# A decoder step on one core: the first norm with tokens on partitions, and its loads in another order

## The chip, the cores and the metric

One core of a Trainium2 chip. The metric is the device time of one launch in microseconds (us). The kernel is written by hand in instruction streams: TensorE (PE in the profile, its weight loads PEld), VectorE (DVE), ScalarE (ACT), GpSimd (POOL) and SyncE (SP), which issues most DMAs. The engines meet only at semaphores.

## The reference, cut to what matters

One layer of a decoder runs for 256 prompt tokens and 8 x 8 sample tokens, 320 in all, of width 2048, in fp32:

```
h = rmsnorm(x) * ln1                       # over the 2048 channels of a token, eps 1e-6
xr, gr, q, k, v, qi, ki, wi, gm_r, gm_a = split(h @ w_in)
q, k = rope(rmsnorm(q)), rope(rmsnorm(k)); qi, ki = rope(qi), rope(ki)
... sparse attention, a linear recurrence, merge, out projection, mixture of experts, per-layer input
```

The change touches only the first line, what is loaded before it, and where two small computations stand that have nothing to do with it.

## The kernel before, in words

Activations lie with channels on partitions: 16 chunks of 128 channels, each 128x320 (tokens on the free axis). A projection is cut into units of 128 output columns. Each unit takes one weight tile of 1 MB and runs 48 matmuls: for each chunk k three products of high and low parts (high x high, low x high, high x low), so that reduced-precision matmuls give fp32 results. `parts_in[k]` holds a chunk's high and low part, `stage` those of a weight tile; ACT writes a high part (`high(t)`, L1876, two halves of 128x1024) and DVE the low part (`low(t)`, L2150, two halves). `RING = 2` raw weight slots and two stages: tile t+2 can be loaded once tile t is split (`tile_split`), and its high part starts once unit t is done. Units 0 to 14 are q (8), k (2), qi (4) and ki, each with a rope; then two units for v, then everything else.

The front, in order:

- SP issues: the first 576 KB of the constants (the identity lies at their end), three loads of the tokens (two of 1024 KB, one of 512 KB), the page table, 14 small vector and state loads, weights 0 and 1, the other constants, the gate weights. Then it waits for `xt_cp` (all raw chunks copied) and writes them out as `x_spill` for the residual, and issues weights 2, 3, ... as slots come free.
- PE waits for all tokens and the first constants. For each chunk it transposes three token tiles into one PSUM bank (L1563); DVE copies the bank to `x0` (L2088), ACT squares it (L1854), and PE adds the squares over the partitions by two steps behind, a matmul of 320 columns with all-ones weights (L1556, `sum_sq`).
- When the 16 sums are in, DVE copies the transposed vectors and states (L2090 to L2093), splits weight tile 0, and runs `normalise`: mean, 128x320 reciprocal (L2130), ACT's root (L1858), then for each chunk a scaling (L2133) and, two chunks behind, the low part (`input_low`, L2156); ACT writes the high part between (L1880).
- PE's unit 0 follows chunk by chunk (L1628).
- DVE then splits weight tile 1 and runs `page_row_numbers` (L2101 to L2106) and `decay_rate` (L2113 to L2125), a chain of some 25 operations on 128x8, each waiting for the one before, and only then takes up the loop over ropes: `lows(unit + 1)`, which is the split of weight tile t+2, then `rope(t)`. PE runs unit t, then the matmuls of rope t-1 (L1641, L1642).
- POOL waits for the row numbers, issues four gathers of index keys (L1483) and clears two buffers of 128x2048 and 128x512 (L1498, L1499).

Two lines carry what sets PE's start of a unit:

```
if k % 8 == 0: pe.wait_ge(tile_split, 2 * t + k // 8 + 1)
if u == 0:     pe.wait_ge(in_split, k + 1)
```

Of the kernel before, what the change touches and what calls it, by code (L numbers as in the profile page):

```python
# [7 lines left out]
ALU = mybir.AluOpType  # L8
# [7 lines left out]
P = 128  # L16
D = 2048
# [321 lines left out]
def build_program(nc, A, O):  # L339
# [21 lines left out]
    with ExitStack() as ctx:  # L361
# [63 lines left out]
        x0 = arena[:, top[0]:top[0] + KD * T].rearrange("p (k t) -> p k t", k=KD)  # L425
        qz = take(2 * NB * P).rearrange("p (j b r) -> p j b r", j=2, b=NB)
# [99 lines left out]
        ident = C("ident")  # L526

        def bank(b, n=512):
# [3 lines left out]
        consts_in, vecs_in, x_in, gates_in, router_in, ple_in = (sem(n) for n in (  # L532
            "consts_in", "vecs_in", "x_in", "gates_in", "router_in", "ple_in"))
# [4 lines left out]
        pages_in, rows_ready = sem("pages_in"), sem("page_rows_ready")  # L538
# [90 lines left out]
        def second_pe(pe, sum_sq):  # L629
# [12 lines left out]
            pe.wait_ge(var_ready, 2)  # L642
# [252 lines left out]
        def second_act(act, squares, root, input_high):  # L895
            router_square(act, KD - 1)
            turn_copy(act, 3, 0)
            act.wait_ge(var_ready, 2)
# [103 lines left out]
            for k in range(KD):  # L1002
                act.wait_ge(h_ready, KD + k + 1)
                input_high(k)
# [16 lines left out]
        def router_add(dve, k):  # L1021

            if k:
                dve.wait_ge(sq_ready, KD + k + 1)
                dve.wait_ge(ss_mm, KD + k)
                nc.vector.tensor_tensor(sq_sum[:, 0:T], sq_sum[:, 0:T], sq2[:, k % 2, :], ALU.add).then_inc(ss_mm, 1)
# [18 lines left out]
        def second_dve(dve, link, normalise, input_low):  # L1045
# [22 lines left out]
            dve.wait_ge(rstd_ready, 2)  # L1068
# [302 lines left out]
        def _(sp):  # L1371

            head = const_at["utri"][0]
            sp.dma_start(const[:, 0:head], A["consts"][:, 0:head]).then_inc(consts_in, 16)
            for tt in range(2):
                sp.dma_start(xtok[:, tt, :], A["x_prompt"][0, P * tt:P * (tt + 1), :]).then_inc(x_in, 16)
            sp.dma_start(xtok[0:NS, 2, :], A["x_sample"].rearrange("b t d -> (b t) d")).then_inc(x_in, 16)
            sp.dma_start(pages[:], A["page_table"].rearrange("(o b) g -> o (b g)", o=1).broadcast_to((P, NB * NPG))
                         ).then_inc(pages_in, 16)
            rows = [("ln1", V_LN1, 16), ("ln2", V_LN2, 16), ("ln3", V_LN3, 16), ("conv_b", V_CB, 8), ("b_a", V_BA, 8),  # L1380
                    ("b_x", V_BX, 8), ("lam", V_LAM, 8)]
            for name, at, n in rows:
                sp.dma_start(vec_raw[at:at + n, :], A[name][0].rearrange("(k p) -> k p", p=P)).then_inc(vecs_in, 16)
            sp.dma_start(vec_raw[V_CW:V_CW + 32, :],
                         A["conv_w"][0].rearrange("j (c p) -> (j c) p", p=P)).then_inc(vecs_in, 16)
            for name, at in (("q_norm", V_QN), ("k_norm", V_KN)):
                for hf in range(2):
                    sp.dma_start(vec_raw[at:at + 1, HD * hf:HD * (hf + 1)], A[name]).then_inc(vecs_in, 16)
            sp.dma_start(st_raw[0:24, :], A["state_conv"][0].rearrange("b j c -> (b j) c")).then_inc(vecs_in, 16)
            sp.dma_start(st_raw[24:32, :], A["state_h"][0]).then_inc(vecs_in, 16)  # L1390
# [33 lines left out]
            sp.wait_ge(xt_cp, KD)  # L1424
# [46 lines left out]
        def _(pool):  # L1471
# [15 lines left out]
            for p in range(4):  # L1487
                if p == 0:
                    pool.wait_ge(xt_cp, KD)
# [5 lines left out]
                if p == 1:  # L1495
                    pool.wait_ge(spill_out, 16)
                    pool.wait_ge(h_ready, KD)
# [50 lines left out]
        def _(pe):  # L1548
            mm = nc.tensor.matmul

            pe.wait_ge(consts_in, 16)
            pe.wait_ge(x_in, 48)

            def sum_sq(norm, k):
                pe.wait_ge(sq_ready, KD * norm + k + 1)
                mm(bank(1, T), C("ones"), (sq if norm == 0 else sq2)[:, k % 2, :], start=(k == 0),  # L1556
                   stop=(k == KD - 1)).then_inc(ss_mm, 1)

            for k in range(KD):
                if k >= 4:  # L1560
                    pe.wait_ge(xt_cp, k - 3)
                for tt, (t0, n) in enumerate(TILES):
                    last = nc.tensor.transpose(bank(4 + k % 4)[:, t0:t0 + n], xtok[0:n, tt, P * k:P * (k + 1)],  # L1563
                                               ident[0:n, 0:n])
                last.then_inc(xt_mm, 1)
                if k >= 2:
                    sum_sq(0, k - 2)

            pe.wait_ge(vecs_in, 16 * 14)
            nc.tensor.transpose(bank(2)[:, 0:NV], vec_raw[0:NV, :], ident[0:NV, 0:NV]).then_inc(pre_t, 1)  # L1570
            for c in range(CR):
                last = nc.tensor.transpose(bank(3)[:, 32 * c:32 * c + 32], st_raw[0:32, P * c:P * (c + 1)],
                                           ident[0:32, 0:32])
            last.then_inc(pre_t, 1)
            sum_sq(0, KD - 2)
            sum_sq(0, KD - 1)

            opened = set()

# [65 lines left out]
            pe.wait_ge(consts_in, 32)  # L1645
            for t in range(len(ropes)):
                unit(unit_at[ropes[t]])
                if t:
                    rope(t - 1)
# [834 lines left out]
```

## Time and profile before

| | |
|---|---|
| runs, us | 1894.15, 1895.68, 1900.68; median 1895.68 |
| profiled execution, span | 1900.4 us |
| PE busy | 1766.1 us, 93% of the span |
| DVE, ACT, POOL busy | 61%, 46%, 6% |
| DMA | 365.49 MB, mean 192 GB/s |
| mean granted TensorE clock | 0.961 |

The times of the runs do not say which of them was profiled; the slowest, 1900.68 us, is 0.3 us above the profiled span, and the median is 4.7 us below it. "Idle before" in the rows is how long an engine stood still ahead of a group, and the arrow says what released it. L numbers are lines of the kernel.

### The profile page before, as it was taken

To read this page: it belongs to the slowest core of one execution; us is meant where nothing else is said; L and a number is where in the kernel's file an instruction comes from. 1 tells how busy PE (TensorE), PEld (TensorE's weight loads), DVE (VectorE), ACT (ScalarE), POOL (GpSimd) and SP (SyncE) were. 2 spreads that over 40 slices of the span, in tenths; PEclk is the share of its full clock that TensorE was granted. 3 is DMA by queue.
4 is the path that set the end of the run, shared out by engine and by line. 5 is a ranking of instruction groups with operands and counts; after the bars stand their busy time and mean duration, and the time that the engine had idled before them with its cause. 6 is when DMAs were issued, how large, how long until landed. Compare 5 with 4: busy or idle time off the path is not lost.

```text
span 1900.4 us, 23168 instructions
## 1 busy us (share of the span) xinstructions
PE 1766.1 (93%) x9602; PEld 1503.6 (79%) x9602; DVE 1150.0 (61%) x1367; ACT 877.8 (46%) x980; POOL 118.4 (6%) x75
## 2 busy tenths in 40 slices
PE   5999888766999999999999999999999999996998
PEld 3899778655787878898699988888888888873998
DVE  3885646788882312332344377887887888884433
ACT  3342355535433434421123356676666666663322
POOL 0100002422320010000000000000000000000000
PEclk9999898877999999999999999999999999997999
DMA  7454333321444536357364568999998999994440
GB/s 227 112 133 124 106 87 87 94 86 67 125 125 133 177 114 208 97 155 269 115 168 133 178 222 287 358 364 302 341 336 291 339 342 349 339 310 127 119 117 28
DMA packets 385912, 365.49 MB, mean 192 GB/s; under 512 B 18389, under 2 KB 361477, under 8 KB 383689
## 3 DMA queue, kind: packets, MB, share of 16 engines
q1 hardware_dynamic: 381704, 345.07, 58.5%
q0 software_dynamic: 4096, 18.88, 2.8%
q8 instruction: 78, 1.28, 0.3%
q14 instruction: 34, 0.27, 0.0%
HBM read 353.19 MB, written 10.72 MB: 191 GB/s over the span
## 4 chain that ended last, share of the span: by engine, by line
PE 82%; DVE 11%; ACT 3%; issue 2%; DMA 1%; SPq 0%; POOL 0%; DVEq 0%; ACTq 0%
PE psum L1628 23%; PE psum L790 19%; PE psum L803 9%; PE psum L1615 7%; PE psum L865 6%; PE psum L752 2%; PE psum L1793 2%; PE psum L773 2%; PE psum L1815 2%; PE psum L1556 1%; PE psum L1790 1%; DVE weights_low L2150 1%; PE psum L858 1%; DVE arena L2294 1%; ACT weights_high L1876 1%
## 5 line engine op out<-in xcount | busy, mean ns | idle before, releaser
L1053 DVE TENSOR_TENSOR weights_low<-arena,weights_high 128x2048 fp32r<-128x2048 f32 x192 | 439.2, 2291 | 96.8 <-ACT weights_high L908 96.6
L1628 PE MATMUL psum<-input_high,weights_high 128*128 128x320 f32 x1264 | 411.1, 325 | 48.9 <-ACT arena L1939 24.9
L908 ACT ACTIVATE weights_high<-arena 128x2048 fp32r<-128x2048 f32 x192 | 367.5, 1915 | 107.2 <-PE psum L803 57.2
L1628 PE MATMUL psum<-input_low,weights_high 128*128 128x320 f32 x1264 | 399.6, 316 | 0.0
L1628 PE MATMUL psum<-input_high,weights_low 128*128 128x320 f32 x1264 | 399.0, 316 | 0.0
L1628 PEld LDWEIGHTS psum<-input_high,weights_high 128*128 128x128 f32 x1264 | 246.1, 195 | 66.2 <-ACT arena L1939 30.1
L1628 PEld LDWEIGHTS psum<-input_low,weights_high 128*128 128x128 f32 x1264 | 246.5, 195 | 1.1
L1628 PEld LDWEIGHTS psum<-input_high,weights_low 128*128 128x128 f32 x1264 | 245.8, 194 | 0.1
L790 PE MATMUL psum<-weights_high,gathered_high 128*128 128x512 f32 x512 | 212.8, 416 | 1.3 <-DVE weights_low L1053 1.3
L2150 DVE TENSOR_TENSOR weights_low<-arena,weights_high 128x1024 fp32r<-128x1024 f32 x128 | 150.7, 1219 | 103.2 <-ACT weights_high L1876 103.2
L1876 ACT ACTIVATE weights_high<-arena 128x1024 fp32r<-128x1024 f32 x162 | 161.9, 1050 | 100.6 <-PE psum L1628 62.4
L790 PE MATMUL psum<-weights_low,gathered_high 128*128 128x512 f32 x512 | 201.8, 394 | 0.0
L790 PE MATMUL psum<-weights_high,gathered_low 128*128 128x512 f32 x512 | 201.7, 394 | 0.0
L1615 PE MATMUL psum<-arena 128*128 128x320 f32 x512 | 139.8, 433 | 0.0
L1615 PEld LDWEIGHTS psum<-arena 128*128 128x128 f32 x512 | 96.4, 190 | 39.5 <-issue 0.7
L790 PEld LDWEIGHTS psum<-weights_high,gathered_high 128*128 128x128 f32 x512 | 96.2, 188 | 23.8 <-DVE weights_low L1053 1.7
L790 PEld LDWEIGHTS psum<-weights_high,gathered_low 128*128 128x128 f32 x512 | 96.1, 188 | 22.6
L790 PEld LDWEIGHTS psum<-weights_low,gathered_high 128*128 128x128 f32 x512 | 96.3, 188 | 22.0
L803 PE MATMUL psum<-weights_high,hidden_high 128*128 128x512 f32 x256 | 105.8, 413 | 1.8 <-DVE hidden_low L1220 1.8
L803 PE MATMUL psum<-weights_high,hidden_low 128*128 128x512 f32 x256 | 101.3, 396 | 0.0
L803 PE MATMUL psum<-weights_low,hidden_high 128*128 128x512 f32 x256 | 101.0, 395 | 0.0
L1510 POOL TENSOR_TENSOR weights_low<-arena,weights_high 128x1024 fp32r<-128x1024 f32 x34 | 82.8, 2455 | 233.4 <-ACT weights_high L1876 233.2
(325 smaller groups left out, 2309.2 us busy)
## 6 DMA issues: line engine op xcount, KB each, us to landing
arena<-in_w SPq DMA_DIRECT2D x384, 512.0 KB, 5.6
arena<-in_w_in SPq DMA_DIRECT2D x64, 1024.0 KB, 5.7
arena<-in_w_out SPq DMA_DIRECT2D x16, 1024.0 KB, 6.0
arena<-in_w_ple_gate SPq DMA_DIRECT2D x16, 1024.0 KB, 6.5
arena<-in_w_br_rnn SPq DMA_DIRECT2D x8, 1024.0 KB, 5.4
arena<-in_w_br_attn SPq DMA_DIRECT2D x8, 1024.0 KB, 5.3
branch_spill<-arena SPq DMA_DIRECT2D x14, 320.0 KB, 6.3
arena<-branch_spill SPq DMA_DIRECT2D x1, 4480.0 KB, 16.5
```

The costliest lines, as they stand in the source:

```text
L752: last = mm(to[:, P * a:P * (a + 1)], htok[:, tt, P * k:P * (k + 1)], S[:, tt, :], start=(tt == 0), stop=(tt == 2))
L773: mm(to, out_chunk(d), ST[:, g % 2, :], start=True, stop=True).then_inc(main["sc_mm"], 1)
L790: last = mm(bank(e % 2), x[:, c:c + P], y[:, 512 * k:512 * (k + 1)], start=(q == 0 and k == 0 and n == 0), stop=(q == 3 and k == 3 and n = ...
L803: last = mm(bank(4 + n), x[:, P * k:P * (k + 1)], y[:, 512 * n:512 * (n + 1)], start=(e % EPG == 0 and k == 0 and a == 0), stop=(e % EPG = ...
L865: last = mm(bank(j % 2, T), x[:, P * k:P * (k + 1)], y[:], start=(k == 0 and n == 0), stop=(k == KD - 1 and n == 2))
L908: nc.scalar.activation(stage[m % STG][0][:], mslots[m % MRING], ACT.Identity).then_inc(s["high"], 1)
L1053: v.tensor_tensor(lo[:], mslots[m % MRING], hi[:].bitcast(F32), ALU.subtract).then_inc(s["split"], 1)
L1510: nc.gpsimd.tensor_tensor(lo[:, c], raw[:, c], hi[:, c].bitcast(F32), ALU.subtract).then_inc(tile_split, 1)
L1615: last = mm(acc[:, 0:T], w[:, k, :], (rnnT if kind == "brr" else qT)[:, k, :], start=(k == 0), stop=(k == 7))
L1628: last = mm(acc[0:m, 0:T], x[:, P * k:P * k + m], y[:], start=(k == 0 and n == 0), stop=(k == KD - 1 and n == 2))
L1876: nc.scalar.activation(stage[t % 2][0][:, c], slots[n % RING][:, c], ACT.Identity).then_inc(tile_high, 1)
L2150: v.tensor_tensor(lo[:, c], raw[:, c], hi[:, c].bitcast(F32), ALU.subtract).then_inc(tile_split, 1)
```

## The change

- **Loads.** SP issues the identity alone (64 KB), token tile 0, tile 1, the samples, weight 0, the 14 vector loads, weight 1, the constants in two pieces, the page table. The tokens have two semaphores: identity and tile 0, tile 1 and samples.
- **Raw transposes by token tile.** PE transposes one tile's 16 chunks at a time, four into one bank. ACT copies tiles 0 and 2 to `x0`, DVE tile 1: 12 copies in place of 16. They serve only the residual.
- **Sums of squares by row.** The 16 squares on ACT, the 16 sums on PE (32 matmul records) and the 128x320 reciprocal and root go. Per token tile one instruction squares and sums along the free axis (DVE for tile 0 and the samples, ACT for tile 1), and mean, root and reciprocal are 128x1 operations.
- **Scaled tokens, transposed again.** ACT (tiles 0 and 1) and DVE (samples) write the tokens times their root into `xn`. PE transposes `xn` chunk by chunk, 48 transposes more, four chunks ahead of unit 0. ACT writes the high part from PSUM with the norm's weight as scale, DVE the low part in one instruction from PSUM.
- **Order on DVE and ACT.** Weight tile 0 is split as before ahead of the first low part, tile 1 behind the last. `page_row_numbers` moves behind rope 10, `decay_rate` behind rope 11.

```diff
-            sp.dma_start(const[:, 0:head], A["consts"][:, 0:head]).then_inc(consts_in, 16)
+            sp.dma_start(ident, A["consts"][:, at_ident:past_ident]).then_inc(x_in[0], 16)
             for tt in range(2):
-                sp.dma_start(xtok[:, tt, :], ...).then_inc(x_in, 16)
-            sp.dma_start(xtok[0:NS, 2, :], ...).then_inc(x_in, 16)
+                sp.dma_start(xtok[:, tt, :], ...).then_inc(x_in[min(tt, 1)], 16)
+            sp.dma_start(xtok[0:NS, 2, :], ...).then_inc(x_in[1], 16)
...
-            for n in range(RING):
-                weight(n)
-            sp.dma_start(const[:, head:], A["consts"][:, head:]).then_inc(consts_in, 16)
+            weight(0)
+            vectors()
+            weight(1)
+            sp.dma_start(const[:, 0:at_ident], ...).then_inc(consts_in, 16)
+            sp.dma_start(const[:, past_ident:], ...).then_inc(consts_in, 16)
+            sp.dma_start(pages[:], ...).then_inc(consts_in, 16)
... PE
+            for tt, (t0, n) in enumerate(TILES):
+                pe.wait_ge(x_in[min(tt, 1)], 32)
+                if tt == 2:
+                    pe.wait_ge(xt_cp, 8)
+                for q in range(4):
+                    for a in range(4):
+                        k = 4 * q + a
+                        last = nc.tensor.transpose(bank(raw_bank(tt, q))[:, n * a:n * (a + 1)], xtok[0:n, tt, P * k:P * (k + 1)],
+                                                   ident[0:n, 0:n])
+                    last.then_inc(xt_mm, 1)
...
+            def scaled(k):
+                if k == 0:
+                    pe.wait_ge(h_ready, 3)
+                if k >= 6:
+                    pe.wait_ge(in_split, k - 5)
+                elif k == 2:
+                    pe.wait_ge(xt_cp, 12)
+                for tt, (t0, n) in enumerate(TILES):
+                    last = nc.tensor.transpose(bank(scaled_bank(k))[:, t0:t0 + n], xn[0:n, tt, P * k:P * (k + 1)],
+                                               ident[0:n, 0:n])
+                last.then_inc(ss_mm, 1)
...
+            AHEAD = 4
+            for k in range(AHEAD):
+                scaled(k)
+            for k in range(KD):
+                if k + AHEAD < KD:
+                    scaled(k + AHEAD)
+                unit(0, range(k, k + 1))
+            pe.wait_ge(pre_cp, 2)
+            pe.wait_ge(consts_in, 48)
... ACT
+            raw_copy(0)
+            x_root(0)
+            act.wait_ge(x_in[1], 32)
+            nc.scalar.activation(xn[:, 1, :], xtok[:, 1, :], ACT.Square, accum_out=x_sums[:, 1:2]).then_inc(sq_ready, 1)
+            x_scale(0)
+            x_root(1)
+            x_scale(1)
+            raw_copy(2)
+            x_root(2)
...
+            high(0)
+            act.wait_ge(pre_cp, 2)
+            for k in range(KD):
+                act.wait_ge(ss_mm, k + 1)
+                nc.scalar.activation(parts_in[k][0][:], bank(scaled_bank(k), T), ACT.Identity,
+                                     scale=vec[:, V_LN1 + k:V_LN1 + k + 1]).then_inc(in_high, 1)
+            for t in split_before[0][1:]:
+                high(t)
... DVE
+            x_square(0)
+            x_variance(0, 1)
+            x_inverse(0)
+            for q in range(4):
+                dve.wait_ge(xt_mm, 4 + q + 1)
+                v.tensor_copy(x0[:, 4 * q:4 * q + 4, P:2 * P], ...).then_inc(xt_cp, 1)
+            x_square(2)
+            x_variance(1, 3)
+            x_inverse(1)
+            x_variance(2, 3)
+            x_inverse(2)
+            dve.wait_ge(var_ready, 7)
+            v.tensor_scalar(xn[0:NS, 2, :], xtok[0:NS, 2, :], x_rstds[0:NS, 2:3], None, ALU.mult).then_inc(h_ready, 1)
...
             low(0)
-            normalise(0, x0, V_LN1, G, lambda k: input_low(0, k))
+            for k in range(KD):
+                dve.wait_ge(in_high, k + 1)
+                hi, lo = parts_in[k]
+                v.scalar_tensor_tensor(out=lo[:], in0=bank(scaled_bank(k), T), scalar=vec[:, V_LN1 + k:V_LN1 + k + 1],
+                                       in1=hi[:].bitcast(F32), op0=ALU.mult, op1=ALU.subtract).then_inc(in_split, 1)
             low(1)
-            page_row_numbers()
-            decay_rate()
...
             for t in range(len(ropes)):
                 lows(unit_at[ropes[t]] + 1)
                 rope(t)
+                if t == 10:
+                    page_row_numbers()
+                if t == 11:
+                    decay_rate()
```

`x_square(tt)` waits for its tokens and is one instruction (`scalar_tensor_tensor`, x * 1.0 * x, with an accumulator); `x_variance` and `x_inverse` are 128x1 operations; `x_root` is ACT's root of 128x1; `x_scale` is one ACT instruction on 128x2048 with the root's inverse as scale; `raw_copy(tt)` copies four banks. Tile 2 has 64 rows.

## Rows read from the trace of the kernel before

**Rows 1.** The page: the chain that ended last, by engine.

```profile
PE 82%; DVE 11%; ACT 3%; issue 2%; DMA 1%; SPq 0%; POOL 0%; DVEq 0%; ACTq 0%
```

**Rows 2.** Chain in order of time, 0 to 75 us: start, us, what.

```profile
2.14 10.20 DMA arena<-in_x_sample
...
16.61 0.72 PE psum L1563 x3
...
28.41 0.42 PE psum L1563 x3
...
61.29 0.08 DVE arena L2113
...
65.82 2.94 DVE arena L2122
```

**Rows 3.** Timeline, 36 to 84 us: start, us, engine, line, operation, [idle before <-releaser].

```profile
36.65 0.28 DVE L2090 COPY arena<-psum 128x114 f32<-128x114 f32 x1 [0.34 <-PE psum L1570]
...
37.33 0.42 DVE L2093 COPY arena<-psum 128x256 f32<-128x256 f32 x1 [0.20 <-PE psum L1572]
...
46.10 0.61 PE L1628 MATMUL psum<-input_high,weights_high 128*128 128x320 f32 x1 [7.61 <-DVE input_low L2156]
...
66.42 1.83 POOL L1498 MEMSET arena<- 128x2048 f32 x1
...
70.63 0.39 PE L1628 MATMUL psum<-input_high,weights_high 128*128 128x320 f32 x1 [3.05 <-DVE weights_low L2150]
...
80.11 0.55 PE L1628 MATMUL psum<-input_high,weights_high 128*128 128x320 f32 x1
```

**Rows 4.** DMAs: x tiles at L1376, issue to landing; first constants.

```profile
DMA to landing us min/median/max: 5.8/7.0/8.1
...
arena<-in_consts SPq DMA_DIRECT2D x1, 576.0 KB, 3.8
```

**Rows 5.** DVE groups by form: busy, mean ns of one, idle before.

```profile
L2150 DVE TENSOR_TENSOR weights_low<-arena,weights_high 128x1024 fp32r<-128x1024 f32 x128 | 150.7, 1219 | 103.2 <-ACT weights_high L1876 103.2
...
L2133 DVE SCALAR_TENSOR_TENSOR arena<-arena 128x320 f32<-128x320 f32 x32 | 17.1, 545 | 1.1 <-ACT arena L1858 1.1
...
L1195 DVE TENSOR_TENSOR gathered_low<-psum,gathered_high 128x512 fp32r<-128x512 f32 x16 | 10.8, 683 | 1.1 <-ACT gathered_high L949 1.1
...
L2345 DVE TENSOR_SCALAR arena<-arena 128x1088 f32<-128x1088 f32 x8 | 6.3, 786 | 0.3
...
L2246 DVE SCALAR_TENSOR_TENSOR arena<-psum,arena 128x2048 f32<-128x2048 f32 x1 | 2.3, 2291 | 4.9 <-PE psum L1683 4.9
```

**Rows 6.** ACT groups by form, same columns.

```profile
L908 ACT ACTIVATE weights_high<-arena 128x2048 fp32r<-128x2048 f32 x192 | 367.5, 1915 | 107.2 <-PE psum L803 57.2 <-PE psum L790 49.9
...
L1906 ACT ACTIVATE arena<-psum,arena 128x320 f32<-128x320 f32 x10 | 5.3, 527 | 23.1 <-PE psum L1628 23.1
...
L1907 ACT ACTIVATE arena<-psum 128x320 f32<-128x320 f32 x10 | 4.3, 428 | 0.0
```

**Rows 7.** Chain in order of time, 0 to 300 us: units 2 and 14; transposes.

```profile
70.63 8.81 PE psum L1628 x48
...
168.20 7.03 PE psum L1628 x48
...
222.40 1.85 PE psum L1701 x8
```

**Rows 8.** Timeline of DVE at rope 11.

```profile
161.60 0.49 DVE L2188 TENSOR_TENSOR arena<-arena 128x320 f32<-128x320 f32 x1
162.01 2.35 DVE L2150 TENSOR_TENSOR weights_low<-arena,weights_high 128x1024 fp32r<-128x1024 f32 x2
```

**Rows 9.** Stretches: PE, PEld, DVE, ACT, POOL busy (count), granted clock, DMA share, GB/s.

```profile
72.00:74.40 2.40, 2.40 (x11) 2.40 (x11) 2.37 (x3) 0.16 (x1) 0.00 (x0) 0.50 0.65 164
...
222.00:225.40 3.40, 3.40 (x16) 2.83 (x15) 1.49 (x3) 1.70 (x4) 0.88 (x1) 0.51 0.18 38
225.40:228.80 3.40, 3.40 (x24) 2.93 (x24) 0.68 (x1) 1.69 (x2) 1.19 (x2) 1.00 1.13 321
```

More of the change, by code:

```diff
@@ L1378, in _ @@
[L1378 to L1390, printed above, removed]
+                sp.dma_start(xtok[:, tt, :], A["x_prompt"][0, P * tt:P * (tt + 1), :]).then_inc(x_in[min(tt, 1)], 16)
@@ L1549, in _ @@
             mm = nc.tensor.matmul
-            pe.wait_ge(consts_in, 16)
-            pe.wait_ge(x_in, 48)
             def sum_sq(norm, k):
[L1555 to L1567, printed above, removed]
+                pe.wait_ge(sq_ready, 3 + KD * (norm - 1) + k + 1)
@@ L1853, in squares @@
                     act.wait_ge(ss_mm, KD * norm + k - 1)
-                nc.scalar.activation((sq if norm == 0 else sq2)[:, k % 2, :], src, ACT.Square).then_inc(sq_ready, 1)
+                nc.scalar.activation(sq2[:, k % 2, :], src, ACT.Square).then_inc(sq_ready, 1)
             def root(norm):
-                act.wait_ge(var_ready, norm + 1)
+                act.wait_ge(var_ready, 7 + norm)
                 nc.scalar.activation(rstd[:], rstd[:], ACT.Sqrt).then_inc(rstd_ready, 1)
-            for k in range(KD):
-                act.wait_ge(xt_cp, k + 1)
-                squares(0, k, x0[:, k, :])
@@ new lines, in x_root, with x_scale @@
+            def x_root(tt):
+                act.wait_ge(var_ready, 2 * tt + 2)
+                nc.scalar.activation(x_roots[0:rows(tt), tt:tt + 1], x_roots[0:rows(tt), tt:tt + 1], ACT.Sqrt
+                                     ).then_inc(rstd_ready, 1)
+            def x_scale(tt):
+                act.wait_ge(var_ready, 2 * tt + 3)
+                nc.scalar.activation(xn[:, tt, :], xtok[:, tt, :], ACT.Identity, scale=x_rstds[:, tt:tt + 1]
+                                     ).then_inc(h_ready, 1)
@@ new lines, in _, with decay @@
+            act.wait_ge(var_ready, 1)
+            nc.scalar.activation(m8[:, 0:1], m8[:, 0:1], ACT.Sqrt)
+            raw_copy(0)
[7 more added lines that the diff above has]
+            x_root(2)
+            def decay():
+                act.wait_ge(lam_dve, 1)
+                link(nc.scalar.activation(spt[:, 1, :], spt[:, 0, :], ACT.Abs))
+                nc.scalar.activation(spt[:, 1, :], spt[:, 1, :], ACT.Exp, scale=-1.0).then_inc(lam_act, 1)
@@ L1977, in _ @@
                     rope_root(t - 1)
+                if t == 11:
+                    decay()
             for i in range(2):
@@ new lines, in x_variance, with x_inverse @@
+            def x_variance(tt, seen):
+                n = rows(tt)
+                dve.wait_ge(sq_ready, seen)
+                v.tensor_scalar(x_roots[0:n, tt:tt + 1], x_sums[0:n, tt:tt + 1], 1.0 / D, EPS, ALU.mult, ALU.add
+                                ).then_inc(var_ready, 1)
+            def x_inverse(tt):
+                n = rows(tt)
+                dve.wait_ge(rstd_ready, tt + 1)
+                v.reciprocal(x_rstds[0:n, tt:tt + 1], x_roots[0:n, tt:tt + 1]).then_inc(var_ready, 1)
```

109 lines of the change are left out of this document (67 added, 42 removed).

## The prediction, made before the result was known

> **What bounds the kernel now.** I read the page's chain by engine first: PE holds 82% of it, DVE 11%, DMA 1% [rows 1]. So time taken from PE's work, or from a place where PE stands still, moves the end, as long as what follows is triggered by PE's progress. After the front it is: a weight is loaded when its slot is split, and a tile's high part starts when a unit ends, so a front that ends earlier shifts the rest.
>
> Then the chain and the timeline of the front. PE's first unit starts at 46.10 us, and PE had stood still for 7.61 us [rows 3]. What lies before it is the samples' load, landed at 2.14 + 10.20 = 12.34 [rows 2]; 16 rounds of transposes and square sums until about 37; weight tile 0's split and the norm. Then PE waits again, 3.05 us ahead of unit 2 at 70.63, because `page_row_numbers` and `decay_rate` stand on DVE ahead of weight tile 2's split [rows 3]. One of their operations, on 8 elements, took 2.94 us [rows 2], while POOL cleared a buffer at 66.42 [rows 3]. Unit 2 itself took 8.81 us where unit 14, with as many matmuls, took 7.03 [rows 7]: the granted clock was 0.50, the 1.2 GHz level, in 72.0 to 74.4, right after PE's idle time [rows 9]. Unit 3 starts at 80.11 [rows 3]; from there units follow each other at PE's pace. So I rebuild the new front on the same clock of time up to unit 3's start.
>
> **The change part by part.**
>
> *Loads.* Token tile 0 landed 5.8 us after its issue at 1.19, so at 7.0; the 576 KB of constants ahead of it at 4.55 [rows 4]. Tile 0's 1024 KB thus took 2.45 us. With 64 KB ahead in place of 576 KB it lands some 1.2 us earlier, at 5.8. Tile 1 landed at 1.66 + 8.1 = 9.8 and the samples at 12.34 [rows 2, 4]. Moved up by 1.2 they come at 11.1; if the samples' last part flows like tile 0, 1.2 us behind tile 1's 8.6, at 9.8. I take 10.3, and 9.8 to 12.3 as ends. SP's queue holds the same transfers (and one more) ahead of `x_spill`; the last weight that a unit waits for, weight 1, is needed at 40 here. Vectors now wait behind weight 0; they have until 18.
>
> *Raw transposes.* Three cost PE 0.72 us in the chain at first and 0.42 later [rows 2]. At the first price 16 cost 3.84: tile 0 from 5.8 to 9.7, tile 1 from 10.3 to 14.1. ACT's copies of tile 0 follow; DVE's last copy of tile 1, 128x512 at 0.68 [rows 5], ends at 14.9. DVE's square of tile 0 (5.8 to 8.1) and ACT's of tile 1 (about 10.8 to 13) lie beside PE's work, and so does ACT's scaling of tile 0.
>
> *The chain of roots.* What follows is serial, because DVE's queue has the samples' square behind tile 1's copies, and tile 1's mean behind that. Square of the samples, as 128x2048 with two inputs, 2.29 [rows 5], to 17.2; mean, ACT's root, inverse: three operations on 128x1. No row here shows one alone in such a chain; the small copies at 36.65 and 37.33 took 0.28 and 0.42 [rows 3], and I take 0.25 each with its semaphore, to 17.9. ACT scales tile 1: 1.92 for 128x2048, and 0.10 more for a scale that is a column, which is L1906 against L1907 [rows 6]: to 20.0. Then it copies the samples' four banks, below 0.43 each [rows 6], to 21.5, and only then takes the samples' root; root and inverse 0.5, to 22.0. DVE scales the samples: 0.79 for 1088 [rows 5], so 1.5 by proportion, and 2.29 if it runs like two inputs. I take 1.4: the scaled tokens are ready at 23.4. This wait is PE's: `scaled(0)`, and behind it unit 0, stand in its queue.
>
> *To the first matmul.* DVE still has the vector and state copies, 36.65 to 37.75 or 1.1 us in the rows [rows 3], to 24.5; the split of weight tile 0, two halves of 1.2 [rows 5], to 26.9; the first low part, 0.55 [rows 5], to 27.4. Meanwhile PE transposes five chunks (3.6 us) from 23.4 and is done at 27.0. Unit 0 starts at 27.5, against 46.1.
>
> *Unit 0.* Gone are the 32 records of square sums, the 128x320 reciprocal and the pass of scaling; added are 48 transposes, of which 11 chunks stand between unit 0's products. DVE now needs 0.55 per chunk and ACT 0.53, so PE is the later one. At the higher clock a chunk's three matmuls are 7.03/16 = 0.44 [rows 7] and its transposes 0.42 [rows 2]; at the lower one 2.40 us hold nine whole ones (11 records, the two at the edges cut) [rows 9], so 0.80 for three, and the transposes 0.72. So 16 x 0.44 + 11 x 0.42 = 11.7 if the clock is high, 20.7 if low throughout. PE stands still for some 5 us before `scaled(0)`, so I count a low start. Unit 2's fall cost 8.81 - 7.03 = 1.8 [rows 7]; with transposes between, I take 2.1. Unit 0 ends at 41.3.
>
> *Unit 1 to 3.* Weight tile 1 is split behind the last low part; ACT's high half starts at about 39, so unit 1 starts at 41.7. Unit 2 has no wait now: units 1 and 2 at 7.03 each and a rope's two matmuls at 0.83 (unit 2's start, 8.81 and 0.83 make rows 3's 80.11 within 0.2) put unit 3 at 57.5. Gain up to here: 80.1 - 57.5 = 22.6.
>
> *The moved chains.* Row numbers (1 us) behind rope 10 are covered; the gathers then start some 95 us later, near 156 on the old clock, and the transposes of their keys stand around 222 [rows 7], long after. `decay_rate` stands behind rope 11, which ended at 162.0, and ahead of weight tile 14's split [rows 8]. That split's first half would be done at 163.2 and is needed at 168.2, where unit 14 starts [rows 7]: 5.0 us of cover. The chain began at 61.29 [rows 2] and ended one half split, 1.22 [rows 5], ahead of PE's start at 70.63 [rows 3], so near 69.3: 8.0 us. Of that 2.94 less some 0.2 was the stall beside POOL [rows 2]: 5.3 clean, so 0.3 beyond its cover. The four gathers put POOL's clearing at about 7 us behind the row numbers again, which is where rope 11 and the chain's head stand; a full stall makes it 3.0, none 0.3. I take 1.2.
>
> Sum: 22.6 - 1.2 = 21.4 us. On the profiled execution that is 1900.4 - 21.4 = 1879.0; its time is 4.7 above the median of the runs shown, so against the median: 1895.7 - 21.4 = 1874.3.
>
> **The rivals.**
>
> *The clock stays low through the mixed loop.* PE gives transposes first, then alternates. For: between 12.5 and 27 PE ran transposes and sums at the 0.72 price for some 15 us before the 0.42 price came [rows 2]. Against: in 222.0 to 225.4 eight transposes took 1.85 of 3.4 us at a granted 0.51, the rest was mostly matmuls, and the next stretch had 1.00 [rows 7, 9]. Price: 20.7 in place of 13.8 in unit 0, and a low start in unit 1 of 1.8: 8.7 us, so 1883.0. The Trainium skill ("TensorE: Matmul & The Clock Gate", Part 4: PE-mode transpose) says that transposes do not count as PE activity in the way that matmuls do; by that rule the loop gives the clock little to rise on and this rival is what happens, and rows 9 leave it open whether the eight transposes or the matmuls behind them raised it.
>
> *The moved decay chain becomes a stall.* POOL's clearing holds DVE the full 2.7 us, PE waits 3.0 ahead of unit 14 and the clock falls as it did ahead of unit 2, 1.8 more. For: the same pair stood beside each other at 65.8 to 68.7 [rows 2, 3]. Against: rope 11's two-input operations may take the overlap. 4.8 in place of 1.2: 1877.9.
>
> *The gain is given back in the front.* Something that follows the front isn't driven by PE: then the shift ends in a wait, at the latest where the first gathered keys are read. I see no such wait (the keys are issued some 60 us ahead of it), so within 0.3% of before: 1895.
>
> *Slower.* Between 200 and 460 us PE stands still again and again and the granted clock falls to 0.51 in places, as in 222.0 to 225.4 [rows 9]. If the shifted front lets PE's waits fall so that the clock is low for longer there, each us of matmuls at the low level costs 0.5. It decides from 43 us more at the low level (21.4/0.5); 50 more would give 1899. Against: the three runs lie within 6.5 us of each other, so such differences are small.
>
> **How the numbers follow.** Forecast 60%, low clock 17%, decay stall 14%, given back 5%, slower 4%. The forecast's own range: loads 0.5 earlier or 2 later, small operations and scaling +-1.5, the low start 2.1 less or 3 more, decay 0.9 less or 1.8 more, and the median of three runs 2 either way: 1869 to 1880. For 8 in 10 the range goes over the clock rival at 1883.0 with the same spread: 1868.5 to 1885. About 0.3% (5.7 us) is what a measurement of this kernel can tell from no change. Faster: 60 + 17 + 14 = 91%; same 5%; slower 4%.
>
> **What would show it.** In the trace after: the first raw transpose near 5.9; the scaled tokens' first transpose near 23.4, and a DVE or ACT chain of small operations ahead of it; first matmul of unit 0 near 27.5, last near 41; no wait of PE on DVE ahead of unit 2; unit 3 at 57.5. A granted clock of 0.50 beyond 35 speaks for the first rival; an idle time of PE over 2 us ahead of unit 14, with the decay chain before it, for the second. The prediction is wrong if unit 0 starts later than 32 because the roots' chain is longer than the rows make it, or if unit 3's gain of 22.6 is no longer there at the v units.

## The result, and the profile after

The changed kernel takes 1884.58 us (median of five runs, 1880.62 to 1891.07), the kernel before 1895.68 in the same rounds (five runs, 1892.46 to 1900.68). The ratio is 0.9944, with an interval of 0.9931 to 0.9956: faster by 11.1 us, about half of the forecast 21.4. The first rival, the clock that stays low through the mixed loop, is what happened, at 1884.6 where it was priced at 1883.0; how much of that agreement is luck is said below. The profiled run after is the one at 1884.58, with a span of 1882.8.

PE's share of the chain and its busy time answer to [rows 1]. From the page of the kernel after, the chain by engine and the busy times:

```profile
PE 81%; DVE 11%; ACT 3%; DMA 3%; issue 2%; SPq 0%; POOL 0%; DVEq 0%; ACTq 0%
...
PE 1753.9 (93%) x9618; PEld 1496.4 (79%) x9618; DVE 1141.8 (61%) x1349; ACT 880.9 (47%) x979; POOL 119.3 (6%) x75
```

PE is still the bound. Of the DMA share, which was 1% before, 20 us are one entry at 853.84, the load of a weight, which the same kernel's second profile (e7 below) does not have in its chain. PE's time was to fall at the front, so the chain of the front comes next, in order of time, answering to [rows 2, 7] (start, us, what):

```profile
2.13 10.09 DMA arena<-in_x_sample
12.27 2.82 PE psum L1581 x16
...
23.38 4.64 PE psum L1603 x15
...
48.03 10.69 PE psum L1655 x63
...
149.49 1.80 DVE arena L2210
...
157.66 7.23 PE psum L1655 x48
```

The samples still land at 12.22 (2.13 + 10.09), and the scaled tokens' transposes start at 23.38 as forecast. The entry of 63 matmuls at 48.03 is unit 0's last 15 and unit 1's 48, so unit 1 starts 48 x 0.147 ahead of its end at 58.56, at 51.5. The timeline of PE, answering to [rows 3], has the starts (start, us, engine, line, operation, [idle before <-releaser]):

```profile
6.43 3.60 PE L1581 MATMUL psum<-arena 128*128 128x128 f32 x16 [6.43 <-DMA arena<-in_x_prompt]
12.27 2.81 PE L1581 MATMUL psum<-arena 128*128 128x128 f32 x16 [2.24 <-DMA arena<-in_x_sample]
...
27.94 0.63 PE L1655 MATMUL psum<-input_high,weights_high 128*128 128x320 f32 x1
...
29.76 0.63 PE L1655 MATMUL psum<-input_high,weights_high 128*128 128x320 f32 x1
...
30.73 0.93 PE L1603 MATMUL psum<-arena 128*128 128x128 f32 x3
31.28 0.18 PEld L1603 LDWEIGHTS psum<-arena 64*128 64x128 f32 x1 [0.33 <-issue]
31.58 0.63 PE L1655 MATMUL psum<-input_high,weights_high 128*128 128x320 f32 x1
32.01 0.47 PE L1655 MATMUL psum<-input_low,weights_high 128*128 128x320 f32 x1
...
51.52 0.31 PE L1655 MATMUL psum<-input_high,weights_high 128*128 128x320 f32 x1
...
59.40 0.55 PE L1655 MATMUL psum<-input_high,weights_high 128*128 128x320 f32 x1
...
67.51 0.55 PE L1655 MATMUL psum<-input_high,weights_high 128*128 128x320 f32 x1
...
157.66 0.34 PE L1655 MATMUL psum<-input_high,weights_high 128*72 128x320 f32 x1 [2.06 <-DVE weights_low L2247]
```

Unit 0 starts at 27.94 (forecast 27.5) and unit 1 at 51.52 (forecast 41.7). So unit 0 took 23.6 us where 13.8 stood in the sum, and from unit 1 to unit 3 it took 16.0 where 15.8 stood; unit 2, at 59.40, has lost its wait. Nearly all of the miss at unit 3, 67.5 against 57.5, lies in unit 0. One chunk of its loop, from its first matmul at 29.76 to the next one's at 31.58, is 1.82 us.

The stretches of PE's front show the clock, with the columns of [rows 9]:

```profile
12.20:13.20 1.00, 0.93 (x9) 0.94 (x9) 0.24 (x1) 0.95 (x1) 0.00 (x0) 1.00 1.19 291
13.20:15.20 2.00, 1.88 (x10) 1.47 (x8) 1.83 (x4) 2.00 (x3) 0.00 (x0) 0.51 0.69 164
...
19.80:23.40 3.60, 0.02 (x1) 0.03 (x1) 1.51 (x3) 3.60 (x8) 0.00 (x0) 0.50 1.14 374
27.90:48.00 20.10, 20.10 (x68) 14.66 (x67) 6.40 (x12) 5.80 (x11) 0.00 (x0) 0.50 0.46 162
...
48.90:50.60 1.70, 1.70 (x8) 1.70 (x8) 1.31 (x2) 1.59 (x2) 0.00 (x0) 0.50 0.00 0
50.60:58.60 8.00, 8.00 (x56) 8.00 (x55) 3.69 (x4) 2.75 (x4) 0.00 (x0) 0.99 0.69 186
```

PE stood still from 19.8 to 23.4, the granted clock was 0.50 (1.2 GHz) then, and it stayed there for the 20.1 us in which transposes and matmuls took turns. It was 1.00 (2.4 GHz) from 50.6, some 2.6 us after the last transposes.

Of the lead, 12.6 us at unit 3 (80.1 - 67.5), about 10 are left at unit 14 (167.8 - 157.7) and 10.3 at what ran before at 200 us. The lead at the end, 17.6 us in this pair of profiles, is not a better number. The span of before's profile, 1900.4, lies 4.7 above the median time, while in the runs whose span and time are both known the span is the shorter one by 1.8 to 2.1; and from 500 to 1000 us two profiles of one kernel drift by 2.6 to 6.0 us against each other (the changed kernel against e7, e1 against e9, e6 against e10). The tables below therefore go by the front and by medians.

### The profile page after: what moved, and what is told of

Its sections match the earlier page's. It is cut to its first block, busy times and chain, and to the rows that moved or that the text cites. A ratio compares the mean times of both kernels' runs of the same rounds, so it can differ in the third digit from the quotient of the medians.

```text
span 1882.8 us, 23167 instructions
## 1 busy us (share of the span) xinstructions
PE 1753.9 (93%) x9618; PEld 1496.4 (79%) x9618; DVE 1141.8 (61%) x1349; ACT 880.9 (47%) x979; POOL 119.3 (6%) x75
## 4 chain that ended last, share of the span: by engine, by line
PE 81%; DVE 11%; ACT 3%; DMA 3%; issue 2%; SPq 0%; POOL 0%; DVEq 0%; ACTq 0%
PE psum L1655 22%; PE psum L805 19%; PE psum L818 9%; PE psum L1642 7%; PE psum L880 6%; PE psum L767 2%; PE psum L1827 2%; PE psum L788 2%; PE psum L1849 2%; DMA arena<-in_w_br_attn 1%; PE psum L1824 1%; PE psum L873 1%; DVE weights_low L2247 1%; DVE arena L2397 1%; ACT weights_high L1939 1%
```

## The experiments

The question was why the clock stayed low in the loop. The expectations name three theories. **Theory A**: because PE had stood still before it. **Theory B**: because transposes stand between the matmuls at all. **Theory C**: because in each chunk PE changes from 128-row tiles to the samples' 64-row tile and back. Ahead of the 64-row weight load the weight loads stand still, 0.33 us in the row at 31.28. The expectations call this PE standing still, but the row is PEld's, and PE's own records have no gap there. Beside these stood the loads, the moved chains, and chance.

In the table, "unit 0 took" runs from its first matmul to unit 1's. Where the loop was quick (e1, e3, e5, e9, e10, e11) that holds a wait of 0.5 to 1.0 us for the split of weight tile 1. The lead is how much earlier than in the kernel before the work starts that stood at 200 us there.

| kernel | unit 0 starts | unit 1 starts | unit 0 took | unit 3 starts | lead at 200 us | one time or median, us |
|---|---|---|---|---|---|---|
| after | 27.9 | 51.5 | 23.6 | 67.5 | 10.3 | 1884.58 (5 runs) |
| e7: after, again | 27.5 | 51.0 | 23.5 | 67.0 | 10.9 | 1887.27 |
| e1: whole rows | 25.9 | 38.0 | 12.1 | 54.1 | 23.8 | 1877.71 |
| e2: PE kept busy | 27.4 | 50.9 | 23.5 | 66.9 | 11.0 | 1890.81 |
| e3: own semaphore | 25.4 | 43.9 | 18.5 | 59.9 | 16.4 | 1885.36 |
| e5: sorted groups | 27.6 | 41.9 | 14.3 | 58.0 | 19.9 | 1882.73 |
| e11: samples first | 28.5 | 50.7 | 22.3 | 66.8 | 11.0 | 1887.53 |
| e9: whole rows, timed | 28.1 | 40.1 | 12.0 | 56.2 | 21.7 | 1875.76 (4 runs) |
| e10: all together, timed | 22.6 | 35.5 | 12.9 | 51.6 | 26.8 | 1873.76 (4 runs) |

**Whole rows (e1).** The 64 empty rows of the samples' tile are cleared, and all three transposes of a chunk are 128 x 128: the same count, more columns, no change of shape.

```diff
+            v.memset(xn[NS:P, 2, :], 0.0)
...
-                for tt, (t0, n) in enumerate(TILES):
-                    last = nc.tensor.transpose(bank(scaled_bank(k))[:, t0:t0 + n], xn[0:n, tt, P * k:P * (k + 1)],
-                                               ident[0:n, 0:n])
+                for tt in range(3):
+                    last = nc.tensor.transpose(bank(scaled_bank(k))[:, P * tt:P * (tt + 1)], xn[:, tt, P * k:P * (k + 1)],
+                                               ident)
```

> The scaled samples' transposes take all 128 rows (rows 64 to 127 are cleared once, their columns are not read), so no chunk switches PE between 128-row and 64-row tiles. In the changed kernel a chunk of the loop takes 1.82 us at the low clock and 0.33 us of it is PE standing still ahead of a 64-row weight load. Theory A, the clock is low only because PE stood still before the loop: the chunk shrinks to about 1.6 us, the granted clock stays 0.50 through the loop, unit 0 ends near 46.5 instead of 48.9. Theory B, transposes between matmuls as such keep the clock low: the same numbers as A here. Theory C, the standstills at the switch keep it low: the granted clock rises to 1.00 inside the loop, before 42 us, and unit 0 ends before 44.

Measured: 1877.71 in one run, a lead of 23.8 us at 200 us in place of 10.3. The stretches of the loop, and three records of one chunk in PE's timeline:

```profile
22.40:25.90 3.50, 3.44 (x15) 3.05 (x16) 3.46 (x7) 2.45 (x6) 0.00 (x0) 0.50 1.05 342
26.80:37.20 10.40, 10.40 (x79) 10.09 (x78) 7.46 (x14) 7.37 (x13) 0.00 (x0) 1.00 0.95 340
```

```profile
28.39 0.49 PE L1603 MATMUL psum<-arena 128*128 128x128 f32 x3
28.63 0.39 PE L1655 MATMUL psum<-input_high,weights_high 128*128 128x320 f32 x1
...
29.41 0.40 PE L1655 MATMUL psum<-input_high,weights_high 128*128 128x320 f32 x1
```

The start is as low as in the kernel after (0.50 in 22.4 to 25.9, behind 3.13 us in which PE stood still), yet the clock is 1.00 from 26.8 on, 0.9 us into the loop, and a chunk takes 0.78 us (28.63 to 29.41) where it took 1.82. Theory A falls by this as the whole account, since PE stood still here too, and so does theory B, since as many transposes stand between the matmuls. Clearing the rows is enough; it takes away three things at once, the change of shape, the weight loads' standstill and the half-filled tile. Unit 0's own 48 matmuls end at 37.3, after 11.4 us, near the 11.7 that the prediction worked out for a loop that is high throughout.

**PE kept busy (e2).** 18 transposes of the identity, whose result nobody reads, stand ahead of the scaled tokens' transposes.

```diff
+            for _ in range(18):
+                nc.tensor.transpose(bank(0)[:, 0:P], ident, ident)
```

> 18 transposes of the identity into a bank that nobody reads stand between the vector transposes and the first scaled chunk, so that PE does not stand still for 3.6 us before the loop (nothing of the result changes). Theory A: the granted clock is 1.00 when the loop begins and stays there; a chunk takes about 1.0 us, unit 0 ends near 40 and unit 3 starts near 58. Theory B or C: the clock falls back to 0.50 inside the loop or never rises, a chunk takes 1.82 us, and unit 3 starts at 67.9 as in the changed kernel.

Measured: unit 0 took 23.5 us, as without them. The stretches ahead of the loop and in it:

```profile
22.60:26.10 3.50, 2.41 (x13) 1.35 (x12) 3.47 (x6) 3.04 (x5) 0.00 (x0) 0.99 0.98 337
...
27.40:50.00 22.60, 22.60 (x76) 17.20 (x77) 8.74 (x16) 7.99 (x14) 0.00 (x0) 0.50 0.42 151
```

And the row of the scaled transposes in PE's timeline:

```profile
23.86 3.28 PE L1606 MATMUL psum<-arena 128*128 128x128 f32 x15 [1.09 <-DVE arena L2190]
```

The clock was 1.00 when the first scaled chunks were transposed, and at 26.1, while PE was still in the five chunks ahead of unit 0's first matmul, it fell. So keeping PE busy ahead of the scaled chunks is not enough. But the loop was not given the high start that was meant for it: it began at 0.50, at 27.4, and PE had still waited 1.09 us for the scaled tokens. Whether this loop would keep a high start is not tested here; e3 bears on it.

**Own semaphore (e3).** Tile 1's transposes no longer wait for the samples: the samples' load counts on a third semaphore (one that is used again later).

```diff
-            pe.wait_ge(x_in[min(tt, 1)], 32)
+            pe.wait_ge(x_in[tt], (32, 16, 16)[tt])
```

> Tile 1 and the samples get semaphores of their own; in the changed kernel tile 1 had landed by 9.7 but PE waited for the samples until 12.27. Tile 1's transposes should start near 10.0 and unit 0 some 2 us earlier, near 26. Theory A: PE's idle time of 2.24 us before the fall of the clock at 13.2 is gone; the fall may come later, but PE still stands still before the loop, so the loop stays at 0.50 and unit 3 starts near 66. Theory B and C: the same, unit 3 near 66. If the clock is 1.00 in the loop without anything else changed, A is far stronger: unit 3 near 56.

Measured: unit 0 starts 2.5 us earlier, at 25.4 (a single run; e1 and e9, which are one kernel, differ by 2.2 in this start), and its loop takes 18.5 us, which none of the theories had said. The clock rose inside it although the 64-row tiles are still there:

```profile
25.40:34.40 9.00, 9.00 (x31) 6.63 (x30) 3.05 (x6) 2.64 (x5) 0.00 (x0) 0.50 1.06 377
34.40:43.20 8.80, 8.80 (x52) 7.14 (x51) 4.57 (x8) 5.39 (x9) 0.00 (x0) 1.00 0.30 80
```

So theory C in its strict form, that this loop can't bring the clock up, is wrong too. The kernel before says the same, in rows that were at hand when the prediction was made: its loop of raw transposes has the same three tiles, with the 64-row one, and from 15.2 us on two matmuls of square sums between them. From its timelines of PE and of the weight loads:

```profile
24.75 0.93 PE L1563 MATMUL psum<-arena 128*128 128x128 f32 x3
25.32 0.18 PEld L1563 LDWEIGHTS psum<-arena 64*128 64x128 f32 x1 [0.33 <-issue]
25.61 1.43 PE L1556 MATMUL psum<-arena 128*128 128x320 f32 x2
...
28.25 0.58 PE L1563 MATMUL psum<-arena 128*128 128x128 f32 x3
28.77 0.81 PE L1556 MATMUL psum<-arena 128*128 128x320 f32 x2
```

Three transposes take 0.86 us from start to start at 24.75 and 0.52 at 28.25: the clock rose near 27, some 12 us into the alternation. (The column of the granted clock reads 1.00 there from the start, which the pace contradicts; it shows a level only behind the first change on record.) So a loop with the 64-row tile came up after 9 us (e3), 12 (before) and 18 (e11, at 46.7), and not within the 20 us of alternation in the kernel after, e2, e4 and e7. What made the difference no run here shows. Once up, it stayed up to the loop's end: 8.8 us in e3, and at the quick pace up to 36 us in the kernel before.

The high part of e3's loop prices the change of shape by itself. In PE's timeline and that of its weight loads:

```profile
35.04 0.58 PE L1603 MATMUL psum<-arena 128*128 128x128 f32 x3
35.35 0.14 PEld L1603 LDWEIGHTS psum<-arena 64*128 64x128 f32 x1 [0.17 <-issue]
35.55 0.41 PE L1655 MATMUL psum<-input_high,weights_high 128*128 128x320 f32 x1
...
36.61 0.42 PE L1655 MATMUL psum<-input_high,weights_high 128*128 128x320 f32 x1
```

A chunk is 1.06 us here (35.55 to 36.61) against 0.78 in e1 at the same clock: 0.28 for the 64-row tile, with a standstill of 0.17 in the weight loads. At the low level a chunk's 1.82 stands against the 1.52 of the prediction's prices (0.80 + 0.72): 0.30, spread over the transposes, which take 0.85 from start to start, and the first matmul behind them, which takes 0.43 before the next can begin where the others take 0.27.

**Sorted groups (e5).** The same transposes with the same shapes, but three chunks at a time, tile by tile: one change of shape for three chunks. With it the matmuls run nine at a time in place of three, and six chunks go ahead of unit 0 in place of five.

```diff
-            def scaled(k):
+            def scaled(ks):
                 for tt, (t0, n) in enumerate(TILES):
-                    last = nc.tensor.transpose(...)
-                last.then_inc(ss_mm, 1)
+                    for k in ks:
+                        last = nc.tensor.transpose(...)
+                        if tt == 2:
+                            last.then_inc(ss_mm, 1)
...
-            AHEAD = 4
+            AHEAD, RUN_K = 6, 3
...
+                unit(0, range(k, min(k + RUN_K, KD)))
```

> Transposes and matmuls alternate in groups of three chunks, and within a group all 128-row transposes come first and the three 64-row ones last: as many transposes of the same shapes as in the changed kernel, but one switch between 128-row and 64-row tiles per three chunks. Theory C (the standstill of PE at each switch keeps the clock low): the granted clock rises inside the loop, unit 0 (first matmul to last) takes 13 to 18 us instead of 23.5. Theory B (transposes between matmuls as such): the clock stays 0.50 through the loop and unit 0 takes about 20 us, 0.3 less for two of three chunks.

Measured: 14.3 us for unit 0, in the range that its expectation gave to theory C. Its stretches, the second to the end of the loop:

```profile
27.60:31.80 4.20, 4.20 (x18) 3.83 (x18) 1.80 (x4) 1.24 (x3) 0.00 (x0) 0.50 1.00 419
31.80:41.20 9.40, 9.17 (x63) 8.12 (x62) 5.59 (x11) 6.25 (x12) 0.00 (x0) 1.00 0.53 153
```

The same matmuls and transposes, with the 64-row tiles in them, let the clock rise 4.2 us into the loop, once the changes are a third as many. That is the rise which the prediction had counted on (4.9 us at the low level, from its 2.1 of extra time). By itself e5 leaves it open whether the fewer changes or the longer runs of matmuls did it; e1, where the matmuls stand in threes, needs no longer runs, and e5, where the 64-row tiles are kept, speaks against the half-filled tile. What both have less of is the change, with its standstill of the weight loads. Together they show it as what delays the rise, though not how.

**The changed kernel again (e7).** Nothing is edited.

> The changed kernel once more. If its loop is low for a cause in the order of the work, unit 0 again takes 23 to 24 us with a granted clock of 0.50 to its end, and unit 3 starts within 1 us of 67.5. If it is a matter of chance when the clock rises (with own semaphores it rose at 34.5, inside the loop), unit 3 may start anywhere between 57 and 68.

```profile
27.50:50.00 22.50, 22.50 (x76) 17.07 (x76) 7.78 (x14) 8.14 (x14) 0.00 (x0) 0.50 0.42 149
```

The stretch of the loop is low throughout again, unit 3 is at 67.0, the lead 10.9. The same came out in e2 and e4, so the low loop is the rule for this kernel and not a chance of one run.

**Chains back (e4) and chains only (e8).** In e4 the row numbers and the decay chain go back ahead of weight tile 2's split; in e8 the kernel before has only these two moved into the ropes.

```diff
 e4
+            page_row_numbers()
+            decay_rate()
...
-                if t == 10:
-                    page_row_numbers()
-                if t == 11:
-                    decay_rate()
```

> Row numbers and decay chain go back behind weight tile 1's split, the rest stays as changed. If the move was worth what the trace of before suggests (a wait of 3.05 and a clock fall of 1.8, against a stall of 2.1 ahead of unit 14 in the changed kernel), unit 3 starts 3 to 5 us later than 67.9 and unit 14's lead over the changed kernel comes back by 2.1: the move's net gain is 1 to 3 us. Rival: the wait ahead of unit 2 hardly comes back since unit 1 begins late anyway: unit 3 within 1 us of 67.9, and the move cost 1 to 2 us.

> The kernel before with only the row numbers and the decay chain moved behind ropes 10 and 11. From the rows of before: the wait of 3.05 us ahead of unit 2 and the low clock behind it (1.8) go, a stall of about 2 ahead of unit 14 comes: unit 3 starts near 75.3 instead of 80.1, unit 14 near 165 instead of 167.8. Rival: PE waits for the split anyway, because the low half of tile 2 comes late for another reason: unit 3 stays above 79.

Measured: in e4 (1887.35 in one run) unit 3 starts at 72.2 (4.7 later) and the lead at 200 us is 7.9 (2.4 less); in e8 (1895.69 in one run, where the kernel before took 1896.09 beside it, so the time alone shows nothing) unit 3 starts at 75.5 (4.6 earlier than before) and the lead is 2.5. The wait in e4's timeline, and units 2, 3 and 14 in e8's chain (where an entry of units 2 and 3 begins 0.4 us behind the unit's first matmul):

```profile
62.68 0.39 PE L1655 MATMUL psum<-input_high,weights_high 128*128 128x320 f32 x1 [2.99 <-DVE weights_low L2246]
```

```profile
67.81 7.04 PE psum L1628 x48
75.92 7.04 PE psum L1628 x48
...
165.50 7.22 PE psum L1628 x48
```

Both ways the move is worth 4.6 to 4.7 us at unit 3, the wait and unit 2's low clock, and gives about half of it back at unit 14, where the decay chain is now late (PE waits there for 1.9 us in e8, for 2.1 in the kernel after, and not in e4): some 2.4 us net.

**Samples first (e11).** Their load is issued ahead of token tile 1's.

```diff
+            sp.dma_start(xtok[0:NS, 2, :], A["x_sample"].rearrange("b t d -> (b t) d")).then_inc(x_in[1], 16)
             sp.dma_start(xtok[:, 1, :], A["x_prompt"][0, P:2 * P, :]).then_inc(x_in[1], 16)
-            sp.dma_start(xtok[0:NS, 2, :], A["x_sample"].rearrange("b t d -> (b t) d")).then_inc(x_in[1], 16)
```

> Only the order of two loads: the samples ahead of token tile 1. In the changed kernel the samples' packets of 8 KB took 0.65 us each, twice those of the 128-row tiles, and they landed at 12.2 though 512 KB less stood ahead of them. If a 64-row load is slow wherever it stands, both have landed no earlier than 11.5 to 12.3. If it is slow because nothing but small packets follows it on the other engines, both have landed by 10, and tile 1's transposes start there, 2 us earlier; unit 0 then starts near 26, with the loop at 0.50 as before.

Measured: the samples landed at 9.7, 2.8 us behind tile 0 (6.9), and tile 1 at 11.89, 2.2 behind them; in the kernel after the samples came 2.56 us behind tile 1 (12.22 against 9.66). So 512 KB to 64 partitions took as long as a tile's 1024 KB to 128, in either place. The later of the two lands at 11.9, which is no gain: with the other order it landed between 11.6 (e1) and 12.5 (e9). Unit 0 starts at 28.5.

**All together (e6, timed as e10) and whole rows timed (e9).** e6 has e1's rows and e3's semaphore; the vectors' loads stand ahead of weight 0; on DVE the mean and inverse of tile 1 go ahead of the samples' square, and the vector copies ahead of the samples' inverse; the decay chain is cut into three parts.

```diff
-                if t == 11:
-                    decay_rate()
+                if t in (11, 12, 13):
+                    decay_rate(t - 11)
...
-            x_square(2)
-            x_variance(1, 3)
+            x_variance(1, 2)
             x_inverse(1)
+            x_square(2)
```

> 128-row transposes of the samples, own semaphores, vectors loaded ahead of weight 0, tile 1's root taken ahead of the samples' square, the vector copies ahead of the samples' scaling, the decay chain in three pieces behind ropes 11, 12 and 13. If the parts add up: unit 0 starts near 22, takes 12, unit 3 starts near 50 (54.1 with the 128-row transposes alone, 2 from the semaphore, 2 from the order), no wait ahead of unit 14 (2.1), so 6 us below the 128-row kernel. If the clock is low in the loop for another reason, unit 0 takes 20 and unit 3 starts near 58.

> The 128-row transposes alone, timed. Its lead over the changed kernel at unit 3 was 13.4 us in the first look; if nothing takes it back, the median is 13 us below the changed kernel's 1884.6: about 1871 to 1873, ratio to before 0.987 to 0.988. If the stage after 500 us takes some of it back as the single runs hint (about 3 us), 1875, ratio 0.989.

> All parts together, timed: unit 3 started at 51.8 and unit 14 without a wait, 4.7 us ahead of the 128-row kernel there. 1867 to 1871, ratio to before 0.985 to 0.987, if the lead is kept; 1871 to 1873 if the stage after 500 us takes 3 us.

Measured: e6 1876.52 in one run, with unit 0 at 22.8, unit 3 at 51.8 and no wait ahead of unit 14. Timed against the kernel before on one chip (1897.19, seven runs), e9 takes 1875.76 (ratio 0.9887, 0.987 to 0.9903) and e10 1873.76 (0.9879, 0.986 to 0.9897). Both miss what was expected first (1871 to 1873, and 1867 to 1871); e9 comes near its second figure, 1875, and e10 misses that too (1871 to 1873). e10's stretches ahead of the high clock and behind its rise, and the first matmuls of its first two chunks:

```profile
22.60:25.20 2.60, 2.60 (x12) 2.51 (x11) 1.70 (x5) 1.39 (x3) 0.00 (x0) 0.50 1.12 184
25.20:34.80 9.60, 9.60 (x73) 9.26 (x71) 6.56 (x12) 6.91 (x12) 0.00 (x0) 1.00 1.01 356
```

```profile
22.65 0.61 PE L1655 MATMUL psum<-input_high,weights_high 128*128 128x320 f32 x1
...
24.09 0.61 PE L1655 MATMUL psum<-input_high,weights_high 128*128 128x320 f32 x1
```

The first chunk, at the low level and with whole rows, takes 1.44 us against the 1.82 of the kernel after: measured like this, the 64-row tile costs 0.38 at that level.

Both are clearly faster than the changed kernel's 0.9944. Of e10's 5.1 us more of lead than e9 at 200 us the medians keep 2.0, and the runs of the two overlap (1870.38 to 1876.20, 1874.09 to 1876.76), so that e10 beats e9 is likely and not shown. The 21.4 us that the prediction gave to the change are what e9 gains (1897.19 - 1875.76 = 21.4): e9 is the change with whole rows and nothing else. That the two agree to the decimal is luck, since e9's runs lie 2.7 us apart.

## Why the prediction was wrong, and where it was right

- **What bounds the kernel**: right. The lead gained in the front is passed on, 10.3 us at 200 us and 11.1 in the medians.
- **Loads**: wrong by 1.9, without effect. The samples landed at 12.22, not 10.3; with 512 KB fewer ahead of them tile 0 came 0.6 us earlier (6.4 against 7.0), tile 1 and the samples 0.1. The error was paid back by tile 1's raw transposes, 2.81 us in place of 3.84 because nine of them ran at the high level, by the copies of the samples' banks, 1.19 in place of 1.5, and by a shorter scaling of the samples.
- **The chain of roots, first matmul**: right in number and partly by luck. Scaled tokens at 23.38 (forecast 23.4) come from errors that cancel. Unit 0 at 27.94 (27.5) was set by PE's own five chunks, 4.6 us where 3.6 stood, and not by DVE's split and first low part, as forecast. The missing 0.2 a chunk is the cost that is missing in unit 0 as well.
- **"Unit 0 ends at 41.3"**: the step that failed. It took 23.6 us in place of 13.8. The term that failed is the 2.1 us for the low start: the clock did not rise 4.9 us into the loop but was at 0.50 from its start to 50.6. That takes the 13.8 to 20.7, the first rival's price. The rest is a cost that had no term: 0.30 us for each of 11 chunks that changes between 128-row and 64-row tiles, 3.3 us, which makes 24.0. The prices of 0.72 and 0.42 for three transposes came from chain entries, which don't hold what PE loses around them; from start to start the kernel before had 0.86 and 0.52.
- **The sum**: 21.4 less the 10.0 that are missing at unit 3 and 0.9 more of waiting ahead of unit 14 leaves 10.5, and 10.3 were measured at 200 us. That the rival's 1883.0 lies so near to 1884.6 is partly luck: it held 1.8 for a low start in unit 1 that did not come, and lacked the 3.3.
- **Why the rival was put at 17%**: [rows 9] were read as transposes that don't hinder the rise. They were eight of one shape followed by matmuls, and not a loop that changes shape twice in each chunk; e1 and e5 against the kernel after show that this was the difference to look for. The nearest row was the one that the prediction itself gave for the rival, the 15 us at the low price in the front of before, with the same three tiles. It went into a chance and not into the sum: 15 us at the low level cost an estimated 6.5 us by the prediction's own prices (15 x (1 - 11.7/20.7)) where 2.1 were taken. The passage that stood behind the rival, the Trainium skill ("TensorE: Matmul & The Clock Gate", Part 4: PE-mode transpose), gave the right direction by a reason that the traces don't bear out: in e1 as many transposes, wider ones, stand in a loop at a granted 1.00.
- **Units 1 to 3**: right, 16.0 against 15.8, with no wait ahead of unit 2.
- **Moved chains**: right in kind, too small in size. The stall ahead of unit 14 is 2.06 us where 1.2 was taken (0.3 to 3.0); the clear on POOL met the chain's first operation for 1.87 us. The sign that the prediction named for its second rival, over 2 us there, is thus just met, but the fall of the clock that belongs to that rival did not come: unit 14 took 7.23 us, against 7.03 before. DVE's and POOL's rows in the timeline of the kernel after:

```profile
148.95 1.83 POOL L1517 MEMSET arena<- 128x2048 f32 x1
...
149.40 1.87 DVE L2210 TENSOR_SCALAR arena<-arena 128x8 f32<-128x8 f32 x1
...
151.95 0.17 DVE L2214 TENSOR_SCALAR arena<-arena 128x8 f32<-128x8 f32 x1
```

- **Given back, slower**: no sign of either. The wait of 2.06 us is the only one in the front that the shift brought.

What stays open: whether it is the weight loads' standstill at the 64-row tile that keeps the clock low, or something else that comes with the change of shape; why e3's loop rose after 9 us and the same loop in e7 did not in 20; and whether the changed kernel's loop would have kept a clock that was high when it began.

## What to carry to other kernels

Before transposes are put between matmuls, look at the shape of each tile: a ragged last tile in an inner loop cost 0.3 us per turn by itself, and 11.5 us in unit 0 together with the clock that stayed low; clearing its empty rows and transposing it whole cost nothing that the front shows. Price a loop by start-to-start times of a stretch that has the same alternation, not by entries of the chain. And where a rise of the clock carries a large term of the sum, take the time of that rise from the row that is most like the new loop, tile shapes included. Here that row was the kernel before's own front, and it was slow to rise.

## What the runs showed of the hardware that was not expected

- Transposes alone raised the clock. In the kernel after PE ran nothing else from 6.43 to about 10; the 16 of tile 0 took 3.60 us, 0.23 each, and the nine of tile 1 in 12.20 to 13.20 took 0.93 in all, 0.10 each, at a granted 1.00, before it fell to 0.51 behind PE's wait of 2.24. The Trainium skill ("TensorE: Matmul & The Clock Gate", Part 4: PE-mode transpose) says that the high level does not engage for transposes, because they don't count as PE's work in the same way; for these fp32 transposes of 128 x 128 that isn't borne out.
- Ahead of a 64-row weight load behind 128-row ones the weight loads stood still for 0.33 us at the low level and 0.17 at the high one, in the kernel after and e3 as in the kernel before.
- A load to 64 partitions was slow: the samples' 512 KB took 2.56 us behind tile 1, and 2.8 as the second load (e11), where tile 1's 1024 KB took 2.2 behind them. A read of sizes alone had put them at half of that.
- One operation on 128 x 8 elements took 1.87 us beside POOL's clearing, where the next ones of that size take 0.17.
